# First projection tile with the contraction outermost, fp32 gate products in four column groups

**Profiler page.** One profiled execution on the slowest core, in us unless ns is written; L12 is line 12 of the kernel. 1 busy time (PEld: TensorE's weight loads), 2 busy tenths in 40 slices (PEclk: granted clock), 3 DMA queues, 4 the chain that ended last, 5 costly groups with the idle time before them and its releaser, 6 DMA issues.

```text
span 715.4 us, 12525 instructions; the slowest of 8 cores (712.1 to 715.4 us)
## 1 busy us (share of the span) xinstructions
PE 699.7 (98%) x5267; PEld 676.6 (95%) x5267; DVE 358.6 (50%) x844; ACT 195.1 (27%) x351; POOL 166.7 (23%) x154
## 2 busy tenths in 40 slices
PE   7999899999999999999999999999999999999995
PEld 6889899999999999999998899999999999999995
DVE  4730393018598899998043254346137334333312
ACT  5776632114211211101002311122122112543223
POOL 1000462222213413222010231363162424000011
PEclk9999999999999999999999999999999999999999
DMA  8999622434525255474079944776775597998461
GB/s 232 310 301 291 197 94 86 148 91 119 129 91 189 60 190 116 165 204 132 22 207 284 278 144 162 200 199 180 250 211 168 183 270 209 316 323 310 125 206 66
DMA packets 49531, 133.38 MB, mean 186 GB/s; under 512 B 9220, under 2 KB 18052, under 8 KB 48932
## 3 DMA queue, kind: packets, MB, share of 16 engines
q1 hardware_dynamic: 37108, 112.63, 53.5%
q10 hardware_dynamic: 12368, 19.96, 8.2%
HBM read 118.95 MB, written 15.66 MB: 188 GB/s over the span
## 4 chain that ended last, share of the span: by engine, by line
PE 85%; DMA 7%; SPq 4%; ACT 1%; POOL 1%; issue 1%; DVE 0%; DVEq 0%; ACTq 0%
PE G L710 20%; PE G L727 16%; PE G L729 16%; PE G L728 16%; PE G L1102 8%; DMA u_first<-x_tok 3%; DMA wr<-w_all 2%; SPq L498 2%; DMA xt<-x_tok 2%; SPq L490 1%; PE X L912 1%; PE X L822 1%; PE G L1117 1%; PE X L974 1%; SPq L484 1%; POOL wparts L628 1%
## 5 line engine op out<-in xcount | busy, mean ns | idle before, releaser
L727 PE MATMUL G<-xhi,wparts 128*128 128x400 f32 (+2 forms) x832 | 267.5, 321 | 2.6 <-POOL wparts L628 2.6
L729 PE MATMUL G<-xhi,wparts 128*128 128x400 f32 (+2 forms) x832 | 264.8, 318 | 0.0
L728 PE MATMUL G<-xlo,wparts 128*128 128x400 f32 (+2 forms) x832 | 264.7, 318 | 0.0
L727 PEld LDWEIGHTS G<-xhi,wparts 128*128 128x128 f32 x832 | 156.6, 188 | 8.3 <-POOL wparts L628 3.2
L728 PEld LDWEIGHTS G<-xlo,wparts 128*128 128x128 f32 x832 | 156.5, 188 | 0.0
L729 PEld LDWEIGHTS G<-xhi,wparts 128*128 128x128 f32 x832 | 156.4, 188 | 0.0
L710 PE MATMUL G<-xs,wr 128*128 128x144 f32 (+1 forms) x976 | 123.4, 285 | 1.2 <-DMA wr<-w_all 1.2
L710 PEld LDWEIGHTS G<-xs,wr 128*128 128x128 f32 x976 | 121.5, 189 | 1.5 <-DMA wr<-w_all 1.4
L628 POOL TENSOR_TENSOR wparts<-wr,wparts 128x1024 fp32r<-128x1024 f32 x29 | 70.7, 2437 | 218.7 <-ACT wparts L1192 218.7
L1192 ACT ACTIVATE wparts<-wr 128x1024 fp32r<-128x1024 f32 x32 | 33.8, 1055 | 91.7 <-PE G L729 85.6
L1941 DVE STREAM_TRANSPOSE VT<-Vt 32x256 f32<-32x256 f32 x64 | 27.9, 436 | 44.5 <-DMA Vt<-s_inputs 43.6
(11 more groups left out here) (401 smaller groups left out, 802.2 us busy)
## 6 DMA issues: line engine op xcount, KB each, us to landing
wr<-w_all SPq DMA_DIRECT2D x107, 512.0 KB, 7.8
w_mid<-w_all SPq DMA_DIRECT2D x28, 512.0 KB, 6.3
w_late<-w_all SPq DMA_DIRECT2D x16, 512.0 KB, 10.9
xt<-x_tok SPq DMA_DIRECT2D x9, 512.0 KB, 11.4
xraw<-x SPq DMA_DIRECT2D x4, 800.0 KB, 21.3
xraw<-x SPq DMA_DIRECT2D x8, 384.0 KB, 9.7
xs<-x_tok SPq DMA_DIRECT2D x5, 512.0 KB, 12.4
abias<-bias_p ACTq DMA_DIRECT2D x4, 640.0 KB, 11.5
```

What stands on the lines that cost most here:

```text
L727: mm(o, whi[:, kh, k % 8], xhi[r][:, k], start=(k == 0), stop=False)
L728: mm(o, whi[:, kh, k % 8], xlo[r][:, k], start=False, stop=False)
L729: return mm(o, wlo[:, kh, k % 8], xhi[r][:, k], start=False, stop=(k == KT - 1))
```

**Old kernel.**

| | before |
|---|---|
| timed runs, us | 720.13, 738.13, 737.7 (median 737.7) |
| profiled execution: its time, us | 717.36 |
| profiled execution: span of the slowest core (core 4), us | 715.4 |
| spans of the eight cores, us | 712.1 to 715.4 |
| PE busy | 699.7 us (98%) |
| DVE, ACT, POOL busy | 50%, 27%, 23% |
| chain that ended last, by engine | PE 85%, DMA 7%, SP queue 4% |
| bytes moved by the DMA in the span | 133.38 MB, 186 GB/s |
| DMA busy share, 40 slices of 17.9 us, the first six | 8, 9, 9, 9, 6, 2 tenths |

**Reference program.**

```python
h = _rmsnorm(x, g)                       # x: tokens x 2048
(aq, ak, av, az, mq, mk, mv, mo, mz, mif, cb, cc, cx, cz, su, sz) = _split(h @ w_in)
gates = mif.astype(jnp.float32) + b_if.astype(jnp.float32)       # 8 columns of w_in
ya = _band_attention_prompt(aq, ak, av, rel_bias)
ym, (C_new, n_new, m_new) = _mlstm(heads(mq, ML_HEADS), heads(mk, ML_HEADS), heads(mv, ML_HEADS),
                                   gates[..., :ML_HEADS], jax.nn.log_sigmoid(gates[..., ML_HEADS:]), ml_state)
...
x = x + (y @ w_out).astype(x.dtype)
y_prompt = _rmsnorm(xp, final_norm_g)
```

**Modification.**

- The first tile is computed with `k` outermost: for each `k`, all three regions, one after the other, into their three banks.
- x is kept in two token regions (384 and 656 tokens) instead of three; regions 1 and 2 are views of the second buffer. A part of x (one or two `k`) is loaded for both, and the arrays in memory are laid out so that each transfer reads one contiguous piece. The same holds for the weight halves and the token rows.
- The gate products are fp32, from the raw x and the gate weights times the norm's gain: five matmuls for each `k`, 32 output columns each (8 used), into four column groups of the PE array, with 256, 256, 256 and 272 tokens. They are issued for two `k` at a time. DVE writes the low part over raw x, so it now waits for them.
- The high part of the second tile's first weight half is made ahead of the first squares; several squares are moved; the copies of the roots, the roots' products and the gate turns are moved by half a tile.
- The warm-up matmuls (16 before, 4 in the tile) are now 12, 6 and 8.

```diff
@@ -102,9 +102,15 @@
 TOK_PARTS = 2 * (CHUNKS + 1)
-WARM_UP, STAY_WARM = 16, 4
-X_PARTS = (8, 4, 4)
+WARM_UP = (12, 6, 8)
+X_PARTS = [range(0, 1), range(1, 2)] + [range(k, k + 2) for k in range(2, KT, 2)]
+PART_OF = [n for n, ks in enumerate(X_PARTS) for _ in ks]
+GATE_COLS = 256 + DT
+SPLIT_AT = (0, REGIONS[1][0], NT)
+GATE_BLOCKS = [(0, 0, 256), (1, 256, 384), (2, 512, 768), (3, 768, NT), (1, 384, 512)]
...
@@ -198,16 +204,22 @@
         RB = [X[:, 2, 0:sizes[0]], X[:, 3, 0:sizes[1]], X[:, 4, 0:sizes[2]]]
-        GX = [X[0:16, 4, 0:sizes[0]], X[0:16, 3, 0:sizes[1]], X[0:16, 1, 0:sizes[2]]]
+        GX = X[:, 4, 0:GATE_COLS]
...
             AREA.append(AREA[-1] + 2 * KT * n * 4)
-        xhi = [lay(AREA[r], f"xhi{r}", [128, KT, n], R) for r, n in enumerate(sizes)]
-        xraw = [lay(AREA[r] + KT * n * 4, f"xraw{r}", [128, KT, n]) for r, n in enumerate(sizes)]
-        xlo = [lay(AREA[r] + KT * n * 4, f"xlo{r}", [128, KT, n], R) for r, n in enumerate(sizes)]
+        split = []
+        for here, n in ((AREA[0], SPLIT_AT[1]), (AREA[1], NT - SPLIT_AT[1])):
+            there, tag = here + KT * n * 4, len(split)
+            split.append((lay(here, f"xhi{tag}", [128, KT, n], R), lay(there, f"xraw{tag}", [128, KT, n]), lay(there, f"xlo{tag}", [128, KT, n], R)))
+        def by_region(part):
+            return [split[0][part]] + [split[1][part][:, :, a - SPLIT_AT[1]:b - SPLIT_AT[1]] for a, b in REGIONS[1:]]
+        xhi, xlo = by_region(0), by_region(2)
         ML, END = AREA[3], AREA[3] + 11616
...
@@ -481,13 +494,14 @@
                 tile, kh = half
-                sp.dma_start(raw(half), w_all[AT[tile], :, 8 * kh:8 * kh + 8, :]).then_inc(wraw[SLOT[q]], 16)
-            def load_x(r, parts):
-                size = KT // X_PARTS[r]
+                sp.dma_start(raw(half), w_all[AT[tile], kh]).then_inc(wraw[SLOT[q]], 16)
+            def load_x(parts):
                 for n in parts:
-                    here = slice(size * n, size * n + size)
-                    sp.dma_start(xraw[r][:, here], x_past[r][:, here, :]).then_inc(x_in[r][n], 16)
+                    ks = X_PARTS[n]
+                    for r in range(2):
+                        sp.dma_start(split[r][1][:, ks.start:ks.stop], x_past[r][ks.start // 2, :, ks.start % 2:ks.start % 2 + len(ks)]).then_inc(x_in[n], 16)
...
@@ -495,7 +509,7 @@
                     sp.wait_ge(sq_done, n - TOK + 1)
-                sp.dma_start(tok_slots[n % TOK][0:rows], x_tok[128 * c:128 * c + rows, D // 2 * half:D // 2 * half + D // 2]).then_inc(tok_in[n % TOK], 16)
+                sp.dma_start(tok_slots[n % TOK][0:rows], x_tok[n, 0:rows]).then_inc(tok_in[n % TOK], 16)
...
@@ -510,23 +524,21 @@
             sp.dma_start(gw[:, :, :], w_gate).then_inc(gw_in, 16)
-            load_x(0, (0,))
+            load_x((0,))
             for half in HALVES:
...
                         here = slice(4 * n, 4 * n + 4)
-                        sp.dma_start(raw(half)[:, here], w_all[0, :, here, :]).then_inc(signal, 16)
+                        sp.dma_start(raw(half)[:, here], w_all[0, 0, :, here, :]).then_inc(signal, 16)
                         if n == 0:
-                            load_x(0, (1,))
+                            load_x((1, 2, 3))
                 else:
...
                 if here == ("su", 0, 0):
-                    load_x(0, (2, 3))
+                    load_x((4,))
                 if here == ("su", 0, 1):
-                    load_x(0, (4, 5, 6, 7))
-                    load_x(1, (0, 1, 2, 3))
-                    load_x(2, (0, 1, 2, 3))
+                    load_x((5, 6, 7, 8))
                 if here == ("su", 1, 1):
...
@@ -613,6 +625,7 @@
             g.memset(eps[:, :], EPS).then_inc(const_done, 1)
+            g.memset(gx[:, :, :], 0.0).then_inc(gx_done, 1)
             pool.wait_ge(const_done, 4)
...
@@ -664,9 +677,9 @@
             pool.wait_ge(gw_in, 16)
-            g.tensor_copy(gx[:, :, 0:8], gw[:, :, :]).then_inc(gx_done, 1)
+            pool.wait_ge(g_in_done, 16)
             pool.wait_ge(gx_done, 1)
-            g.tensor_tensor(gx[:, :, 8:16], gw[:, :, :], gx[:, :, 0:8].bitcast(F), SUB).then_inc(gx_done, 1)
+            g.tensor_tensor(gx[:, :, 0:8], gw[:, :, :], gcol[:, :].unsqueeze(2).broadcast_to([128, KT, 8]), MUL).then_inc(gx_done, 1)
             low_w(HEAVY[2], 0)
...
@@ -739,29 +752,39 @@
                         last.then_inc(bank_full, 1)
+                    if j < len(after):
+                        after[j]()
                 if kh == 0:
...
+                def warm(n):
+                    for _ in range(n):
+                        mm(X[:, 0, 0:128], ident[:, :], ident[:, :], start=True, stop=True)
+                warm(WARM_UP[0])
                 pe.wait_ge(gx_done, 2)
-                for r in range(3):
-                    for k in range(KT):
-                        if (r, k) == (0, 4):
-                            for _ in range(STAY_WARM):
-                                mm(X[:, 0, 0:128], ident[:, :], ident[:, :], start=True, stop=True)
-                        pe.wait_ge(x_low, KT * r + k + 1)
-                        gate_products(r, k)
-                        kh = k // 8
-                        if (r, k) == (0, 0):
-                            pe.wait_ge(lo_early, 1)
-                        if r == 0 and k in (4, 8):
-                            pe.wait_ge(*low_ready(HEAVY[0], kh))
+                gate_products(0)
+                warm(WARM_UP[1])
+                gate_products(1)
+                warm(WARM_UP[2])
+                pe.wait_ge(lo_early, 1)
+                for k in range(KT):
+                    kh = k // 8
+                    if k % 2 and k + 1 < KT:
+                        gate_products(k + 1)
+                        gate_products(k + 2)
+                    if k in (4, 8):
+                        pe.wait_ge(*low_ready(HEAVY[0], kh))
+                    for r in range(3):
+                        if r < 2:
+                            pe.wait_ge(x_low, 2 * k + r + 1)
                         last = three_products(G[:, r, 0:sizes[r]], kh, r, k)
-                        if (r, k) == (2, 7):
-                            last.then_inc(heavy_first, 1)
-                    last.then_inc(bank_full, 1)
+                        if k == KT - 1:
+                            last.then_inc(bank_full, 1)
+                    if k == 7:
+                        last.then_inc(heavy_first, 1)
...
@@ -770,18 +793,22 @@
-            def gate_products(r, k):
-                for n, part in enumerate((xhi, xlo)):
-                    last = mm(GX[r], gx[:, k], part[r][:, k], start=(k == 0 and n == 0), stop=(k == KT - 1 and n == 1))
-                if k == KT - 1:
-                    last.then_inc(gate_mm, 1)
+            def gate_products(k):
+                pe.wait_ge(x_in[PART_OF[k]], 32)
+                for n, (j, t0, t1) in enumerate(GATE_BLOCKS):
+                    r, at = int(t0 >= SPLIT_AT[1]), t0 - 256 * j
+                    last = mm(GX[32 * j:32 * j + 32, at:at + t1 - t0], gx[:, k], split[r][1][:, k, t0 - SPLIT_AT[r]:t1 - SPLIT_AT[r]],
+                              start=(k == 0 and n < 4), stop=(k == KT - 1), skip_group_check=True)
+                last.then_inc(gate_read, 1)
...
                 for c in range(CHUNKS + 1):
-                    n = 128 if c < CHUNKS else DT
-                    last = tr(X[0:n, 0, 16 * c:16 * c + 16], gr[:, 128 * c:128 * c + n], ident[0:16, 0:16])
+                    n, j = (128, c // 2) if c < CHUNKS else (DT, 3)
+                    at = 128 * c - 256 * j
+                    last = mm(X[0:n, 0, 8 * c:8 * c + 8], gr[:, at:at + n], ident[:, 32 * j:32 * j + 8], start=True, stop=True)
                 last.then_inc(gate_mm, 1)
...
@@ -789,6 +816,10 @@
                 tr(X[0:ROWS, 1, 128:256], gtok[:, 1], ident[:, :]).then_inc(gate_mm, 1)
+            def roots_and_rows():
+                spread_roots()
+                gate_rows()
...
@@ -1024,18 +1055,14 @@
-            for _ in range(WARM_UP):
-                mm(X[:, 0, 0:128], ident[:, :], ident[:, :], start=True, stop=True)
             first_heavy()
...
                     heavy_half(tile, 0)
-                    if n == 2:
-                        spread_roots()
-                    if 1 <= n <= 4:
-                        (gate_turn, gate_rows, gate_ends, gate_columns)[n - 1]()
-                    heavy_half(tile, 1)
+                    if n in (1, 4):
+                        {1: gate_turn, 4: gate_columns}[n]()
+                    heavy_half(tile, 1, {2: (lambda: None, roots_and_rows), 3: (lambda: None, gate_ends)}.get(n, ()))
                     if name == "mk" and i > 0:
...
@@ -1341,17 +1369,16 @@
             act.wait_ge(g_in_done, 16)
-            high_x(0, range(1))
+            high_x(range(0, 1))
             act.wait_ge(w_first, 16)
             fn(whi[:, 0, 0:4], raw(HALVES[0])[:, 0:4], ACT.Copy).then_inc(hi_early, 1)
-            high_x(0, range(1, 4))
+            high_x(range(1, 4))
```

(131 more changed lines are left out.)

**After the run.** Slower: a run takes 2.1% more time than it did.

Timed first, the changed kernel took 735.36 us (median of four executions, 735.2 to 735.4), the kernel before 729.22 us (median of four: 720.13, 720.73, 737.7, 738.13). The ratio given for it is 1.0207, 95% interval 1.0163 to 1.0251; it is 735.36 over 720.43, the mean of the two faster executions of the kernel before, while over the median of all four it would be 1.008. The executions on the two sides did not have the same granted clock of TensorE, so the ratio has to be read core by core: in the profiled execution of the changed kernel four cores have a lower mean granted clock and a longer span than the other four.

The account below looks back on a forecast made before the run. TensorE was taken to set the time from the second tile on, the DMA in the first; 4.7 us plus 1.81, less half to one, made 5.5 us off 717.4: about 712 us, range 704 to 721.

Parts of the forecast that it names:

- The starting point: Whole kernel: 5.5 us taken from the profiled 717.4 us, giving about 712 us.
- The gates in four column groups: First tile, TensorE: fp32 gate products run side by side, about 0.5 us for each k, 8 us in all.
- The rival of groups that do not overlap: First tile: gates cost 28 us, the tile ends at about 56 us, time near 725 us; slower outcome given 0.05.
- The first tile bound by the arrival of x: First tile: TensorE needs some 31 us, last x comes at about 39 us, tile ends at 43.5 to 44 us.
- The start of the second tile: Second tile: its high weights go ahead of two squares, so it starts at about 44.2 us, 4.7 us gained.
- The wait at the third tile: Third tile: its 1.81 us wait for GpSimd should go, its high part being no longer behind the squares.
- The gate chain keeps its place: Gate chain: claimed to stay where it was; no time was set against it.
- Half a microsecond to one for squares and roots: Third tile: this much gain taken back, as squares and roots come close to the tile's second half.

**Why the prediction was wrong, and where it was right.**

**The main cause of the measured outcome is the granted clock, not the work that the change added or removed.** The first timing gave 735.36 us for the changed kernel against 729.22. In each of its executions on record at least two cores spent a stretch in mid-kernel at a lower granted clock (0.81 of full speed from about 380 to 538 us on core 2). Their mean clock was 0.955 to 0.957 and their spans near 733 us. Of the four executions of the kernel before, the two at 720.13 and 720.73 us were free of most of it, to judge by their times (their clocks are not on record), and the given ratio of 1.0207 compares with these two. In the same executions the cores at 0.996 or more took 711.8 us (mean) with the change, and 713.7 us without it in the profiled execution of the kernel before. Timed again, with no execution free of low-clock stretches, the unaltered changed kernel took 737.48 us against 740.89 (ratio 0.9949), with equal mean clocks of 0.9615 and 0.9614; and once more on another chip, where all but one execution of the two kernels ran at full clock, 713.86 us against 717.47 (ratio 0.9952, interval 0.9937 to 0.9966). So the change makes the kernel 0.5% faster both at a mean clock of 0.96 and at full clock. What lowers the clock on a pair of cores in one execution and not in the next was not found. In the two later timings the change does not do it. For the first it is not settled: all five executions of the changed kernel had the stretch, and by their times two of five of the kernel before.

The Trainium skill ("TensorE: Matmul & The Clock Gate", section "Seeing it yourself") tells of a peak-current limiter that takes a whole die to 13/16 of the clock once three of its cores run dense matmuls. The level agrees with the 0.81 seen here. The rest does not: all eight cores ran dense matmuls at 0.997 for whole executions, and the clock fell on pairs, such as cores 2 to 5 with 0, 1, 6 and 7 near full clock.

**The starting point: the step that failed and put the time outside the range.** The prediction took 5.5 us off the profiled 717.4 us, an execution at a mean clock of 0.998 on its slowest core, and its range ended at 721 us. Two of the three timed executions in the table before were at 737.7 and 738.13 us. The higher level was there to be read, and a range or a case for it was missing. What the runs showed in its place is a time of 735.36 us with spans near 733 us on the cores that had the stretch at 0.81. At full clock the forecast of 712 us is 1.9 us under the measured 713.86, and 3.6 us are gained where 5.5 were forecast.

**The gates in four column groups: right.** The forecast was 0.5 us for each k; it is 0.53, against some 0.95 us of the fp32r products before. The rival of groups that do not overlap would have needed 1.75 us. The Trainium skill ("TensorEngine Tiling (Array Packing)", section "Key Properties") says that tiles of the array can load and multiply in parallel, and the trace agrees, with 0.53 us in place of 1.75. One reading behind the forecast was off: the 32 records of the product in four column groups, taken for 32 products in 0.8 us, are 16 products of 128 tokens, two records each. They take 0.4 to 0.5 ns a token against about 1.75, and so give the quarter that was used; 32 products would have given less than an eighth.

**The first tile bound by the arrival of x: wrong, though its end came out near.** The forecast was that TensorE needs some 31 us for it, less than x takes to arrive, that the last part of x is there at about 39 us, and that the tile ends at 43.5 to 44 us. On core 4 the last part of x was there at 37.01 us, and TensorE took it up at 38.98. It had last waited for x at 22.47 us (26.77 at the latest on any core) and was busy without a gap from 24 to 44 us. Two k cost it 4.12 us, not the 3.9 that 31 us make, so 33 us for sixteen. The last product starts at 44.27 us. So the tile is bound by TensorE from its middle on, and the end is near the forecast because x came two microseconds sooner while TensorE needed two more: that is luck. The start of the second tile was forecast at 44.2 us and a gain of 4.7; it is 45.25 on core 4, and 3.8 us are gained on average. Also missed: the three banks fill at one moment, and their evictions stand behind a square on ScalarE. TensorE waits 0.5 to 1.2 us for them on the four cores at full clock. The new place of the high part is needed: with the old order put back the second tile waited 2.55 us for it on core 4, and the kernel was 1.2 us longer at a common clock. On three cores the granted clock was 0.50 for 3 to 4 us after that wait, which delayed them by another 1.6 us.

**The wait at the third tile: right on the core looked at, too large for the others.** It was taken as 1.81 us and did go. But in the kernel before it stood on four of eight cores, 0.7 us on average. With the new order alone the kernel before became 0.3 us shorter at a common clock, which the scatter does not tell from nothing.

**"The gate chain keeps its place": wrong, and 1.2 us.** The turn of the gates had been nine transposes of 16 rows, in all 0.6 us; it became nine fp32 products with all 128 rows as weights, 18 records in 1.92 us. It stands between the halves of a tile, on TensorE, the engine that sets the end. Made in three products it took 0.59 us and the kernel 1.1 us less.

**Half a microsecond to one for squares and roots: too small, and at another place.** The squares cost nothing at the third tile. But the products that spread the roots had moved half a tile back and started at 88.58 us instead of 85.95, while the fourth tile came 3.4 us sooner. GpSimd's three scalings, which need the roots, stand ahead of the split of that tile's second weight half, and TensorE waited about 1.27 us for it on each core at full clock. With the split moved ahead of the third scaling no core waited, and the kernel was 1.2 us shorter at a common clock. The later roots alone are not enough for this wait. On the cores that waited, GpSimd's second scaling took 7.6 us instead of 3.1, because sixteen operations of DVE (4.58 us) fell into it. This step was in no forecast. In the five profiled executions with the split in its old place, 35 cores had the long scaling and waited, and 5 had the short one and did not. Nor is the long scaling enough: it stood on four cores of the kernel before too, where the roots were there earlier, and none of them waited at the fourth tile.

The sum on average over the cores at full clock in the first timing: 3.8 for the first tile, less 1.2 for the turn, plus 0.7 for the third tile's wait, less 1.3 for the split, and a last 0.2 that is not traced to a step: 1.8 us, and the mean spans differ by 1.9. The time is that of the slowest core, and the slowest of the kernel before were those with a wait at the third tile (714.4 to 715.4 us, the others 712.1 to 713.1). So the times differ by more: 3.6 us at full clock, where 5.5 were forecast and the mean spans differ by 2.5.

**What to carry to other kernels.**

Before a ratio of a per cent or two is put down to a change, look at the granted clock of every core in the executions on both sides; compare cores at equal clock, or fit spans against clock, and give a forecast a case for each level that the times before already show. A wait read from one core is that core's: look at all of them before its size goes into a sum. When the end of a stage comes out as forecast, look for the engine that had no gap before it: the number can be right and the limit another. When a stage ends sooner, list what must be ready at its new end on the other engines, and price again each small step that stands on the busiest one, above all when its operands change from a few rows to the full array. Ask as well which operations of DVE and GpSimd will now fall together.

**What the runs showed of the hardware.**

- The granted clock falls on pairs of cores. In one execution cores 2 to 5 had 0.956 to 0.957 and the other four 0.996 to 0.998; in another cores 0, 1, 4, 5, 6 and 7 were low.
- The stretch at 0.81 lasted some 158 us on a core whose TensorE was busy throughout. In the next timing it came in shorter pieces from mid-kernel on, and both kernels had mean clocks of 0.96. In the last, on another chip, whole executions ran at 0.997, but one of the kernel before had two pairs at 0.822 and 0.856, at 815.38 us.
- A span follows the mean clock: 5 us for each 0.01, by the fit over 320 spans of cores.
- After a wait of 1.85 to 2.55 us near 45 us, three cores ran on at the full granted clock for about a microsecond and then at 0.50 for 3 to 4 us; a fourth, after 2.04 us, kept 1.00.
- Twenty fp32 records in four column groups (two k of 1040 tokens) take 1.05 us, where one product of 1040 tokens at full width took 1.75 us from its start to the next instruction's.
- DVE and GpSimd hold each other up in this stage, both ways. A DVE operation on 36 x 128 values took 7.60 us while GpSimd scaled and split, against 0.21 us for the same line in the kernel before. GpSimd's scaling of 128 x 1040 values took 7.6 us with DVE's 4.58 us of work in it, and 3.1 without. The Trainium skill ("SBUF — State Buffer", section "Who interferes with whom") says that of the two the one that issues first gets the shared ports for its whole instruction while the other is blocked. The trace agrees that one stands still while the other works; but the DVE operation (100.20 to 107.80 us) waited for the rest of one GpSimd instruction and for two more behind it.
